# Expert tiles with the weights standing: gate and up come out turned, and down follows in the same tile

### Which function is being tuned?

```python
D_MODEL = 1024; D_FF = 512; N_EXPERTS = 16; TOP_K = 2
def hier_moe(h, w_rg, w_re, w_gate, w_up, w_down):
    ...
    order = jnp.argsort(flat_e)
    tok = order // TOP_K
    gs = jnp.bincount(flat_e, length=N_EXPERTS).astype(jnp.int32)
    xs = t[tok]
    act = jax.nn.silu(lax.ragged_dot(xs, w_gate, gs)) * lax.ragged_dot(xs, w_up, gs)
    out = lax.ragged_dot(act, w_down, gs) * flat_w[order][:, None].astype(t.dtype)
    y = jnp.zeros_like(t).at[tok].add(out)
    return y.reshape(b, l, d)
```

### What was edited?

For gate and up the roles of the operands change places. The weights (128x128 blocks) stand, the turned rows (128 columns) move, in 4 output blocks of 8 steps each instead of 8 steps of 512 columns, so the result has the feature dimension on its partitions. silu(gate) * up then already has the form that down wants, and the four transposes and the copy are gone. Down follows in the same tile. ScalarE starts silu after gate, VectorE multiplies after up. In the queue of loads, down's load goes ahead of the next gate and up.

```diff
@@ loads
                     def ahead(j, s, e, e_next, last=False):
+                        if not isinstance(j, int) or j > first:
+                            load_expert(2, e, j)
                         pair(j + 1, e_next)
                         if not last:
                             load_rows(j + 2, s, j + 1)
-                        if not isinstance(j, int) or j > first:
-                            load_expert(2, e, j)
@@ TensorE
-                def gate_up_mm(s, j):
...
-                        for k in range(KD):
-                            last = W.matmul(bk[which], xsT[:, s, k, :], w[:, k, :], start=(k == 0), stop=(k == KD - 1))
-                        last.then_inc((gate_done, gate_up)[which], 1)
+                def gate_or_up(which, s, j):
+                    if which == 0:
+                        pe.wait_ge(x_Tc, j + 1)
+                        if not isinstance(j, int) or j > 0:
+                            pe.wait_ge(acted, j)
+                    weights(which, j)
+                    w = ring[:, MOE_SLOT[which], :].rearrange("p (k n) -> p k n", k=KD)
+                    for c in range(4):
                         for k in range(KD):
+                            last = W.matmul(bk[which][:, c * P:(c + 1) * P], w[:, k, c * P:(c + 1) * P], xsT[:, s, k, :],
+                                            start=(k == 0), stop=(k == KD - 1))
+                    last.then_inc((gate_done, up_done)[which], 1)
 
                 def down_mm(s, j):
-                    pe.wait_ge(act_Tc, j + 1)
+                    pe.wait_ge(acted, j + 1)
...
-                            last = W.matmul(bk[4 + 2 * s + h], aT[:, s, k, :], w[:, k, h * 512:(h + 1) * 512], start=(k == 0), stop=(k == 3))
+                            last = W.matmul(bk[4 + 2 * s + h], aT[:, s, k * P:(k + 1) * P], w[:, k, h * 512:(h + 1) * 512], start=(k == 0), stop=(k == 3))
...
-                def turn_act(s, j, more=True):
...
                 def multiply_tiles(first, count):
+                    def tile(s, j, nth, last=False):
+                        for which in range(2):
+                            gate_or_up(which, s, j)
+                        if not last:
+                            turn_rows(1 - s, j + 1, nth)
+                        down_mm(s, j)
...
-                            gate_up_mm(s, j)
-                            turn_rows(1 - s, j + 1, t2 + (first // 2 + 1))
-                            down_mm(1 - s, j - 1)
-                            turn_act(s, j)
...
+                            tile(1 - q, t2 * 2 + (first + 1 + q), t2 + (first // 2 + 1))
@@ ScalarE
                 def expo(j):
-                    act.wait_ge(gate_up, j + 1)
+                    act.wait_ge(gate_done, j + 1)
...
-                def copy_act(s, j):
...
@@ VectorE
                 def act_tile(s, j):
                     dve.wait_ge(sig_e, j + 1)
                     if not isinstance(j, int) or j > 1:
-                        dve.wait_ge(act_T, j - 1)
-                    tt(fa[:, s, :], fe, bk[1], ALU.mult).then_inc(acted, 1)
+                        dve.wait_ge(down_ok, j - 1)
+                    dve.wait_ge(up_done, j + 1)
+                    tt(aT[:, s, :], fe, bk[1], ALU.mult).then_inc(acted, 1)
...
                 def activate_tiles(first, count):
                     copy_rows(0, first)
-                    copy_rows(1, first + 1)
                     act_tile(0, first)
...
-                            act_tile(s, t2 * 2 + (first + 1 + q))
-                            copy_rows(1 - s, t2 * 2 + (first + 2 + q))
+                            s, j = 1 - q, t2 * 2 + (first + 1 + q)
+                            copy_rows(s, j)
+                            act_tile(s, j)
+                    copy_rows(1, first + count - 1)
                     act_tile(1, first + count - 1)
```

More of the change, by code:

```diff
@@ L335, in build @@
         xsT = T(2, KD, P)
-        fe, fa, aT, fo = T(D_FF), T(2, D_FF), T(2, 4, P), T(2, D_MODEL)
+        fe, aT, fo = T(D_FF), T(2, D_FF), T(2, D_MODEL)
         T = Carve(arena, D_MODEL, tmp0)
@@ L359, in build @@
         gate_done = sem("gate_done")
-        x_T, x_Tc, gate_up, sig_e, acted, act_T, act_Tc, down_ok, out_ok = (
-            sem(n) for n in ("rows_turned", "rows_copied", "gate_up_done", "expo_done", "acted", "act_turned", "act_copied",
-                             "down_done", "out_copied"))
+        x_T, x_Tc, up_done, sig_e, acted, down_ok, out_ok = (
+            sem(n) for n in ("rows_turned", "rows_copied", "up_done", "silu_done", "acted", "down_done", "out_copied"))
         LATE = ("slots", "dve_step", "rows_ready", "combined", "next_sq", "next_var", "next_ln", "next_rs")
-        loop_sems = xrow_in + out_stored + [x_T, x_Tc, gate_done, gate_up, sig_e, acted, act_T, act_Tc, down_ok, out_ok]
+        loop_sems = xrow_in + out_stored + [x_T, x_Tc, gate_done, up_done, sig_e, acted, down_ok, out_ok]
         block = ctx.enter_context(nc.Block())
@@ L477, in load_expert @@
                     else:
-                        sp.wait_ge((gate_done, gate_up, down_ok)[which], j)
+                        sp.wait_ge((gate_done, up_done, down_ok)[which], j)
                     m = (w_gate, w_up, w_down)[which]
@@ L520, in _ @@
                 sp.wait_ge(x_Tc, 2)
-                sp.wait_ge(act_Tc, 1)
+                sp.wait_ge(acted, 1)
                 late = [signal(n).sem for n in LATE]
@@ L917, in turn_rows @@
                     pe.wait_ge(xrow_in[s], half_j * 16 + 16)
[L918 to L921, removed]
+                    if not isinstance(j, int) or j > 0:
+                        pe.wait_ge(x_Tc, j)
                     for i in range(KD):
@@ L945, in down_mm @@
                         for k in range(4):
-                            last = W.matmul(bk[4 + 2 * s + h], aT[:, s, k, :], w[:, k, h * 512:(h + 1) * 512], start=(k == 0), stop=(k == 3))
+                            last = W.matmul(bk[4 + 2 * s + h], aT[:, s, k * P:(k + 1) * P], w[:, k, h * 512:(h + 1) * 512], start=(k == 0), stop=(k == 3))
                     last.then_inc(down_ok, 1)
-                def turn_act(s, j, more=True):
[L951 to L956, removed]
-                def multiply_tiles(first, count):
-                    last = first + count - 1
+                def multiply_tiles(first, count):
+                    def tile(s, j, nth, last=False):
[4 more added lines that the diff above has]
+                        down_mm(s, j)
                     turn_rows(0, first, first // 2)
-                    gate_up_mm(0, first)
-                    turn_rows(1, first + 1, first // 2)
-                    turn_act(0, first)
+                    tile(0, first, first // 2)
                     with pe.Fori(0, (count - 2) // 2) as t2:
                         for q in range(2):
-                            s, j = 1 - q, t2 * 2 + (first + 1 + q)
-                            gate_up_mm(s, j)
-                            turn_rows(1 - s, j + 1, t2 + (first // 2 + 1))
-                            down_mm(1 - s, j - 1)
-                            turn_act(s, j)
[L971 to L974, removed]
+                            tile(1 - q, t2 * 2 + (first + 1 + q), t2 + (first // 2 + 1))
+                    tile(1, first + count - 1, None, last=True)
                 multiply_tiles(0, MAIN)
@@ L1209, in finish_tiles @@
                     expo(first)
-                    copy_act(0, first)
                     with act.Fori(0, (count - 2) // 2) as t2:
                         for q in range(2):
[L1213 to L1216, removed]
+                            store(q, t2 * 2 + (first + q), t2 + first // 2)
+                            expo(t2 * 2 + (first + 1 + q))
+                    store(0, last - 1, last // 2)
                     expo(last)
-                    store(0, last - 1, last // 2)
-                    copy_act(1, last)
                     store(1, last, last // 2)
@@ L1646, in copy_rows @@
                     if not isinstance(j, int) or j > 1:
-                        dve.wait_ge(gate_up, j - 1)
+                        dve.wait_ge(up_done, j - 1)
                     for h in range(2):
@@ L1657, in activate_tiles @@
                         for q in range(2):
-                            s = 1 - q
-                            act_tile(s, t2 * 2 + (first + 1 + q))
-                            copy_rows(1 - s, t2 * 2 + (first + 2 + q))
+                            s, j = 1 - q, t2 * 2 + (first + 1 + q)
+                            copy_rows(s, j)
+                            act_tile(s, j)
+                    copy_rows(1, first + count - 1)
                     act_tile(1, first + count - 1)
```

### What did one profiled run look like?

How to read it: one execution, slowest core, us unless ns; L and a number is a source line. 1 busy time by engine, 2 the same in 40 slices (tenths; PEclk the granted TensorE clock), 3 DMA queues, 4 the chain that set the end, 5 groups by cost and what they waited for, 6 DMA issues and landing times.

```text
span 2384.9 us, 20374 instructions
## 1 busy us (share of the span) xinstructions
PE 2140.3 (90%) x7874; PEld 1278.5 (54%) x7874; DVE 613.2 (26%) x1325; ACT 387.1 (16%) x853; POOL 191.4 (8%) x208
## 2 busy tenths in 40 slices
PE   6999999999995799999299999989999949999981
PEld 5656655577753344444176575546777424444440
DVE  3355444400114000000244553343011230000003
ACT  2222333200001001110112233340000000110111
POOL 0420131100000000000200101220000010000001
PEclk9999998799998899999699999898999979999995
DMA  6842201112112689997350212010221146999964
GB/s 251 253 154 108 73 1 49 45 53 106 71 71 108 234 337 335 334 335 279 134 228 36 96 68 73 1 58 36 76 117 53 55 162 246 334 335 336 335 255 141
DMA packets 44583, 379.77 MB, mean 159 GB/s; under 512 B 4838, under 2 KB 5094, under 8 KB 26316
## 3 DMA queue, kind: packets, MB, share of 16 engines
q1 hardware_dynamic: 30028, 326.13, 36.7%
q0 software_dynamic: 9856, 35.66, 4.8%
q10 hardware_dynamic: 4608, 16.78, 1.7%
HBM read 319.29 MB, written 59.26 MB: 159 GB/s over the span
## 4 chain that ended last, share of the span: by engine, by line
PE 86%; DVE 3%; issue 3%; DMA 3%; POOL 2%; ACT 2%; POOLq 0%; SPq 0%; DVEq 0%; ACTq 0%
PE psum L573 30%; PE psum L935 19%; PE psum L584 14%; PE psum L946 9%; PE psum L763 2%; PE psum L563 2%; PE psum L923 1%; PE psum L809 1%; PE psum L595 1%; PE psum L749 1%; ACT arena L1126 1%; POOL slot_in L1759 1%; DMA ring<-in_w_down 1%; PE psum L775 1%; DMA arena<-slot_out,slot_i 1%
## 5 line engine op out<-in xcount | busy, mean ns | idle before, releaser
L573 PE MATMUL psum<-arena,ring 128*128 128x288 f32 x2944 | 722.6, 409 | 0.0
L573 PEld LDWEIGHTS psum<-arena,ring 128*128 128x128 f32 x2944 | 561.9, 191 | 158.7 <-issue 3.0
L935 PE MATMUL psum<-ring,arena 128*128 128x512 f32 x1024 | 447.9, 596 | 2.8 <-DVE arena L1649 2.8
L584 PE MATMUL psum<-ring,arena 128*128 128x512 f32 x768 | 338.1, 596 | 2.6 <-DVE arena L1530 2.6
L935 PEld LDWEIGHTS psum<-ring,arena 128*128 128x128 f32 x1024 | 193.2, 191 | 234.9 <-issue 231.4
L946 PE MATMUL psum<-ring,arena 128*128 128x512 f32 x512 | 231.3, 606 | 16.8 <-DMA ring<-in_w_down 16.8
L584 PEld LDWEIGHTS psum<-ring,arena 128*128 128x128 f32 x768 | 144.6, 191 | 183.8 <-issue 183.8
L1642 DVE TENSOR_TENSOR arena<-arena,psum 128x512 f32<-128x512 f32 x32 | 22.0, 687 | 591.0 <-ACT arena L1190 591.0
L946 PEld LDWEIGHTS psum<-ring,arena 128*128 128x128 f32 x512 | 97.2, 195 | 129.2 <-issue 129.2
L563 PE MATMUL psum<-const,arena 128*128 128x128 f32 (+4 forms) x512 | 70.4, 281 | 75.3 <-DVE arena L1283 57.4
L563 PEld LDWEIGHTS psum<-const,arena 128*128 128x128 f32 (+4 forms) x512 | 56.9, 144 | 103.5 <-DVE arena L1283 58.2
(11 more groups left out here) (251 smaller groups left out, 1500.0 us busy)
## 6 DMA issues: line engine op xcount, KB each, us to landing
ring<-in_w_dense SPq DMA_DIRECT2D x32, 2048.0 KB, 8.1
ring<-in_w_gate SPq DMA_DIRECT2D x32, 2048.0 KB, 8.5
ring<-in_w_up SPq DMA_DIRECT2D x32, 2048.0 KB, 7.7
ring<-in_w_down SPq DMA_DIRECT2D x32, 2048.0 KB, 8.7
arena<-slot_in SPq DMA_DIRECT2D x32, 512.0 KB, 8.4
slot_out<-arena ACTq DMA_DIRECT2D x32, 512.0 KB, 8.1
slot_in<-zero POOLq DMA_DIRECT2D x24, 512.0 KB, 11.7
out<-arena SPq DMA_DIRECT2D x5, 2048.0 KB, 6.2
```

The costliest lines, as they stand in the source:

```text
L573: last = W.matmul(b.ap[:, 0:HALF], w[:, k, cc * P:cc * P + P], rhs[:, k, half * HALF:(half + 1) * HALF], start=(k == 0), stop=(k == lhs_k ...
L584: last = W.matmul(b.ap[0:rows(t), :], src[:, k, tok(t)], win(name)[:, k, :], start=(k == 0), stop=(k == KD - 1))
L935: last = W.matmul(bk[which], xsT[:, s, k, :], w[:, k, :], start=(k == 0), stop=(k == KD - 1))
```

### How long did it take before?

| | before |
|---|---|
| median of 3 runs | 2397.95 us (2389.79 to 2399.14) |
| profiled execution, its own time | 2386.74 us |
| its span in the trace | 2384.9 us |
| TensorE busy | 2140.3 us, 90% |
| gate and up products, L935 | x1024, 447.9 us |
| down products, L946 | x512, 231.3 us |
| turned rows, L923 | x256, 35.0 us |
| turned activations, L955 | x128, 19.3 us |
| HBM over the span | 159 GB/s |

### What was expected?

TensorE was taken to limit the expert stage. Per layer -8.3 -3.1 -2.0 -6.9 +8.1 +3.3 = -8.9 us, two layers -18 us, gave 2380 us, range 2366 to 2430 us.

### What happened to the run time?

The kernel needs nearly the same time, 0.42% less.

| | before | after |
|---|---|---|
| median of 20 runs each | 2393.39 us (2385.27 to 2401.53) | 2384.24 us (2376.04 to 2391.32) |
| ratio after / before | | 0.9958, 95% interval 0.9946 to 0.9971 |
| span of the profiled execution | 2384.9 us | 2374.9 us |
| steady tile, start to start of gate | 21.92 us | 22.38 us |
| expert stage, first layer | 790.46 to 1155.70 = 365.24 us | 788.84 to 1148.38 = 359.54 us |

A stage runs here from the first gate product to the end of the last down product. The change made the kernel about 0.4% faster. The two stages together are 5.70 + 6.16 = 11.9 us shorter, although every steady tile is 0.46 us longer.

The account below looks back on a forecast made before the run.

Parts of the forecast that it names:

- The pace of short records: Gate and up: 128 records of 128 columns at 111 ns each take 14.2 us, +0.5 us a tile.
- The strongest counter-case: Gate and up: 125 ns a record, tiles lose 1.8 us more each, 57 us in all, 2437 us; slower had 0.25.
- The turned activations: Each expert tile: the four turnings go, -0.43 us.
- The handover to down: Down after its own tile's multiplication (0.68 us), only turned rows (0.88 us) between: 0.15 us exposed a tile.
- The ends: First and last tile of each expert stage: the gain is there, while the steady tile stays almost unchanged, 21.9 to 22.1 us.
- -8.3 (wait): Last down product of a layer: its 8.30 us wait for weights goes, as they load under 14 us of products.
- -3.1 (clock): Last down product of a layer: no longer partly at half clock, where it took 10.17 us for 7.03.
- -2.0 (first tile): First tile of a layer: its 1.98 us wait for the activation goes.
- +0.9 (the last handover seen): Last tile of a layer: the handover to down exposes 0.9 us more there.

### Why the prediction came out on the right side, with a gain that was too large

The prediction was 2380 us, a gain of 18 us on the 2397.95 us of the kernel before, and gave its highest chance, 0.55, to a gain of over 0.5%. The kernel after took 2384.24 us, 9.2 us less between medians, and by the ratio 0.42% less (0.29% to 0.54%). The side is right, the gain is half of the forecast one. That the time lies only 4 us beside 2380 us is in part luck. The kernel before came out at 2393.39 us over 20 runs, and 18 us less would have been 2375 us.

**The main cause of the measured 0.4%.** Before the change, down of the last tile waited 8.30 us (first layer; 8.48 us in the second) for its weights, because down ran one tile late and had a single slot that the down product before was still reading; then it took 10.17 instead of 7.03 us, since the granted clock had fallen to 0.50 in the wait. After the change it waits 0.88 us and takes 7.13 us. Removing only this wait from the old kernel, by loading the last down weights into the slot that gate had left, made each stage 8.90 and 8.35 us shorter and gave a ratio of 0.9925 (0.9896 to 0.9953); swapping the operands without the new order gave 1.0030 (1.0012 to 1.0047). The gain of the change is that wait with the slow product behind it, and the 1.98 us wait of the first tile, minus what its tiles lose.

**The pace of short records: right, within 1%.** The prediction took 111 ns a record from attention products of the same shape (8 in 0.89 us) and made gate and up 14.2 us of it. Measured: 128 records in 14.29 us, 111.6 ns each, in the steady tiles, with the DMA busy 0.88 to 0.91 of its time in stretches of 60 us (0.83 over the whole stage). A quarter of a 512-column record is 13.73 us / 32 / 4 = 107.3 ns, so the short records cost 4.3 ns each more, 0.55 us a tile. The strongest counter-case, that 111 ns would not hold over 128 records (125 ns, 2437 us), did not come. (The stated range ended at 2430 us, below it.) One weight load lasts 193 ns and still a record leaves every 111.6 ns, so loads overlap the products and each other; the load for the turned rows starts at 916.33 us, while up's last record runs until 916.61 us. The Trainium skill, TensorE: Matmul & The Clock Gate, section "Part 2: What happens when you issue a matmul", says that the queue pulls weight loads ahead of products in flight; the trace agrees, by these numbers.

**The turned activations: right.** Four transposes, 0.44 us a tile, are gone. Against the 0.55 us of shorter records the swap costs 0.11 us a tile: with the swap alone a tile took 22.04 us, before 21.92 us.

**The handover to down: this step was sized too small.** The prediction let down follow its own tile's multiplication with only the turned rows between, and put what stays exposed at 0.15 us a tile, without a row for the way from TensorE to VectorE and back. It put the steady tile at 21.9 to 22.1 us, though its own terms (0.51 - 0.43 + 0.15 on top of 21.92) give 22.15 us. The handover is 0.35 us: between the last up record and the first down record lie 0.30 us until VectorE starts, 0.69 us of multiplication and 0.13 us back, 1.12 us, and the eight transposes cover 0.87 us; then 0.10 us more in down's own records, whose first weight load starts no earlier than the product. The steady tile is 22.38 us. With the multiplication made in two halves, so that down could start on the first, 0.27 us of it came back in a steady tile (22.11 us) and 4.17 and 2.77 us in the stages. Most of the 0.30 us ahead of VectorE could be read in the trace of before: ScalarE started 0.20 to 0.29 us after TensorE had gone on to the next product (805.88 for 805.68 us, 823.23 for 822.94 us), and the record before ended 0.16 us after the next had started (823.10 us).

**The ends: right in size, one wait read in part only.** Predicted for a layer were -8.3 (wait), -3.1 (clock), -2.0 (first tile) and +0.9 (the last handover seen). From the end of the last up product to the end of the first layer's stage it was 1155.70 - 1129.91 = 25.79 us with two down products and one turning, and is 1148.38 - 1140.37 = 8.01 us with one: 25.79 - 2 * 6.87 - 0.44 = 11.6 us of waits and clock against 8.01 - 6.87 = 1.1 us. The first tile's wait of 1.98 us is gone too, with a down product at that place. With the swap alone, which has none there, TensorE waited 1.56 us for the copy of the next rows. The prediction had read the 1.98 us as a wait for the activation. The multiplication did end last, but VectorE first made that same copy:

```profile
806.75 1.29 DVE L1649 TENSOR_TENSOR arena<-psum,small 128x512 f32<-128x512 f32 x2 [16.35 <-PE psum L923]
807.96 0.68 DVE L1642 TENSOR_TENSOR arena<-arena,psum 128x512 f32<-128x512 f32 x1
```

**The sum.** In us for one layer:

| term | predicted | measured (first layer) |
|---|---|---|
| end of the stage: wait and half clock, less the handover seen there | -8.3 - 3.1 + 0.9 = -10.5 | -11.6 + 1.1 = -10.5 |
| first tile's wait | -2.0 | -2.0 |
| turnings | -6.9 | 16 * -0.44 = -7.0 |
| short records | +8.1 | 16 * 0.55 = +8.8 |
| handover in 15 or 16 tiles | 16 * 0.15 = +2.4 | 15 * 0.35 = +5.2 |
| sum | -8.9 | -5.5 (the stage: -5.70) |

Two layers: -18 us predicted, -11.9 us in the stages, -10.0 us in the span of the trace, -9.2 us between the medians. Of the 3.4 us a layer by which the two sums differ, 2.8 us are the handover and 0.7 us the short records.

**What stays open.** The tiles, stages and waits come from one trace of each kernel. Outside the two stages these traces differ by more than the change is worth, in code that no edit touches: 1654 us before, 1656 after, 1664 with the swap alone, 1666 with the last down loaded early (span less the two stages). Between 400 and 500 us, for example, the granted clock was 0.86 in the first two and 0.83 and 0.82 in the others. This may be why the swap alone, 3.4 us longer in its stages, measured 9 us longer between medians, with an interval of 0.12% to 0.47% that just holds the 3.4 us; it is not shown. What sets the clock from one execution to the next there was not tried.

### What carries over to other kernels?

In a stage that TensorE bounds, look at its first and last tile as well as at the steady one: a product that runs one tile late with a single weight buffer hides nothing at the end of the loop, and the price here was the load (8.30 us) plus a stretch at half clock (3.1 us). Look whether such a wait can be removed alone, by loading the last tile into a buffer that has fallen free; here that brought at least as much as the new order and the swapped operands together. When a software pipeline is shortened, price each handover as the way to the other engine (0.30 us here), plus that engine's work (0.69 us), plus the way back (0.13 us) and the slower start of the product (0.10 us), and set it against what covers it (0.87 us). Cutting the work in halves, with a signal for each, took 0.27 of the 0.35 us back.

### What did the runs show of the hardware?

**Short waits in each tile can cost clock too.** In the kernel before with only the order changed, so that down follows in the same tile, TensorE was idle 2.5 us of about 4 us between up and down, in two pieces, and in some tiles the granted clock fell just behind it, while down was already running. Engines by stretch of that kernel:

```profile
1017.10:1021.10 4.00, 1.51 (x13) 1.04 (x11) 1.89 (x3) 1.18 (x2) 0.00 (x0) 1.00 0.86 291
1021.10:1023.00 1.90, 1.90 (x4) 0.89 (x5) 0.00 (x0) 0.00 (x0) 0.00 (x0) 0.74 1.05 448
1023.00:1025.00 2.00, 2.00 (x4) 0.93 (x3) 0.00 (x0) 0.00 (x0) 0.00 (x0) 0.50 0.87 363
1025.00:1027.00 2.00, 2.00 (x5) 0.76 (x4) 0.00 (x0) 0.00 (x0) 0.00 (x0) 0.90 0.10 39
...
1043.60:1047.70 4.10, 1.61 (x14) 1.15 (x12) 1.89 (x3) 1.18 (x2) 0.00 (x0) 1.00 0.86 272
1047.70:1054.80 7.10, 7.10 (x17) 3.27 (x18) 0.00 (x0) 0.00 (x0) 0.00 (x0) 1.00 0.54 228
```

The same wait was followed by 0.50 (1.2 GHz) in the first tile, where down took 8.82 us, and by 1.00 (2.4 GHz) in the next, where it took 7.13 us, 1.7 us less. In this trace slow and fast tiles mostly alternate, 17 slow ones of 32; what decides between them was not tried. In the kernel after the change, with 0.25 us idle a tile, the clock is 1.00 in both stages behind their first gate and up (0.91 in those). The Trainium skill, TensorE: Matmul & The Clock Gate, section "Part 1: The HAM clock gate (the "warmup" mystery)", says that the throttled state is the default and that activity releases it, and that the moment of the release varies from run to run with where the work falls. By that the wait of 8.30 us before the last down product, in the kernel before, is followed by half clock, and the trace agrees (0.50 for 6.1 us).

**Dense weight loads cost little.** In the kernel after, records of 128 columns, 4096 in all and each with its own float32 weight load of 193 ns, ran at 111.6 ns a record in the steady tiles, at full clock beside a DMA that moved 305 GB/s over the stage. That is 4.3 ns more than a quarter of a record of 512 columns.
